# Four column buffers in the convolution input's place, and a finished chunk's squares one slot later, in a hybrid decoder block

## What was changed

The WAL buffers become four instead of two and lie where the convolution's transposed input UT is written later (the place has held x tiles in the front stage, so the first four loads wait for the last norm). The clearing of UT's two pad columns moves from the front to slot 45, after the last late ada product. Band 8 of the convolution weights no longer waits for the late columns. ScalarE's squares and GpSimd's power and scaling of a finished chunk move from the second to the third slot behind the chunk's end, and the tail transposes from the seventh to the eighth.

```diff
--- before.py
+++ after.py
@@ -176,7 +176,7 @@
 
 
 SK = 2
-TAIL_LAG = 7
+TAIL_LAG = 8
 BUDGET = [6.1, 6.1, 6.9, 6.9, 6.9]
 LN_SLOTS = 11
 GAP_COST = 2
@@ -352,7 +352,7 @@
         t4 = V(188.25 * KB, F32, 384, parts=4)
         hank = V(164.5 * KB, F32, 4, 256)
 
-        WAL = [V(o_AN + 8 * KB + i * 4096, F32, 1024) for i in range(2)]
+        WAL = [V(o_T + i * 4096, F32, 1024) for i in range(4)]
 
         WGA = [V((193 + 2 * i) * KB, BF16, 8, 128) for i in range(7)] + [V(145 * KB, BF16, 8, 128)]
         WOA = V(o_BW, BF16, 4, D)
@@ -383,7 +383,7 @@
         d_pk, d_cbc, d_lam, d_tab, d_scr, d_hank, d_cbb = [sem("d_" + n) for n in
                                                           ("pk", "cbc", "lam", "tab", "scr", "hank", "cbb")]
         d_wad = [sem("d_wad%d" % i) for i in range(8)]
-        d_wal = [sem("d_wal%d" % i) for i in range(2)]
+        d_wal = [sem("d_wal%d" % i) for i in range(4)]
         d_x = [sem("d_x%d" % i) for i in range(16)]
         d_wv, d_wglu, d_woc, d_woa, d_wout, d_fg = [sem("d_" + n) for n in ("wv", "wglu", "woc", "woa", "wout", "fg")]
         d_wqk = [sem("d_wqk%d" % i) for i in range(2)]
@@ -517,12 +517,13 @@
                 x_load(t)
             e.dma_start(out=CBB, in_=bass.AP(cb_d.tensor, 0, [[0, 128], [1, 512]])).then_inc(d_cbb, 16)
             for j in range(32):
-                if j >= 2:
-                    q.wait_ge(v_adl, j - 1)
+                if j >= 4:
+                    q.wait_ge(v_adl, j - 3)
                 else:
-                    q.wait_ge(v_xs1, 4)
+                    q.wait_ge(v_xs1, NT)
+                    q.wait_ge(v_ada, 16)
                 m = 16 + j
-                e.dma_start(out=WAL[j % 2], in_=wadaT_d[m * 128:(m + 1) * 128, :]).then_inc(d_wal[j % 2], 16)
+                e.dma_start(out=WAL[j % 4], in_=wadaT_d[m * 128:(m + 1) * 128, :]).then_inc(d_wal[j % 4], 16)
 
             for t in range(NT):
                 if t == 0:
@@ -589,9 +590,6 @@
                 if t == 11:
                     qk_load(1)
 
-            g.wait_ge(v_xs1, NT)
-            g.inc(e.memset(UT[:, :, 0:2], 0.0), g_z)
-
             def norm2_power(t):
                 g.wait_ge(v_tv2, t + 1)
                 half_power(rsB[:, t:t + 1], tvB[:, t:t + 1], 1, g_rs2)
@@ -604,8 +602,6 @@
                 g.wait_ge(d_w2[n % 2], 16 * (n // 2 + 1))
                 if n == 0:
                     g.wait_ge(p_v, NT)
-                if n == 8:
-                    g.wait_ge(v_adl, 33)
                 if n in BW_PREV:
                     g.wait_ge(p_f, NUM[("cv", BW_PREV[n], 0)] + 1)
                 w = W2[n % 2]
@@ -625,6 +621,10 @@
                     h = 2 if s_ == 20 else 3
                     g.wait_ge(p_f, NUM[("k", h - 2, 3)] + 1)
                     qk_load(h)
+                if s_ == 45:
+
+                    g.wait_ge(v_adl, 33)
+                    g.inc(e.memset(UT[:, :, 0:2], 0.0), g_z)
                 if nband < 10 and s_ == (10 + 4 * nband if nband < 8 else 30 + 2 * nband):
                     bands(nband)
                     nband += 1
@@ -644,8 +644,8 @@
                     g.own()
                     g.inc(e.tensor_tensor(out=oe[:, 0, :, 0:128], in0=oe[:, 0, :, 0:128], in1=oe[:, 1, :, 0:128],
                                           op=ALU.add), g_dd)
-                if s_ - 2 in ENDS:
-                    k = CH[ENDS[s_ - 2]]
+                if s_ - 3 in ENDS:
+                    k = CH[ENDS[s_ - 3]]
                     g.wait_ge(a_sqd, k + 1)
                     g.inc(e.tensor_scalar(out=TVQ[k % 3], in0=SSQ[k % 3], scalar1=1.0 / 128, scalar2=EPS, op0=ALU.mult,
                                           op1=ALU.add))
@@ -1236,9 +1236,9 @@
 
             def late_ada(j):
                 m = 16 + j
-                v.wait_ge(d_wal[j % 2], 16 * (j // 2 + 1))
+                v.wait_ge(d_wal[j % 4], 16 * (j // 4 + 1))
                 v.own()
-                v.inc(e.scalar_tensor_tensor(out=WAL[j % 2], in0=WAL[j % 2], scalar=1.0, in1=CBC, op0=ALU.mult, op1=ALU.mult,
+                v.inc(e.scalar_tensor_tensor(out=WAL[j % 4], in0=WAL[j % 4], scalar=1.0, in1=CBC, op0=ALU.mult, op1=ALU.mult,
                                              accum_out=CADA[:, m:m + 1]), v_adl)
                 if j == 31:
                     v.own()
```

## What the kernel has to compute

```python
def reference(x, c, ...):                      # x (8, 2048, 1024), c (8, 1024)
    c_act = silu(c)
    ada = c_act @ w_ada[0] + b_ada[0]          # 6 x 1024 columns
    sh1, sc1, gt1, sh2, sc2, gt2 = split(ada, 6)

    h = rmsnorm(x, norm1_g) * (1.0 + sc1) + sh1
    q, k, v, glu, gates = split(h @ w_in)      # 4 heads, q and k in two halves of 64, v 128 wide
    # per head: w = softmax(q1 k1 / 8 + bias) - lam * softmax(q2 k2 / 8 + bias), causal; a = w @ v
    a = rmsnorm(diff_attention(q, k, v, lam, rel_bias), attn_sub_g) * 0.8
    a = a @ w_o_attn

    u = u_lin * sigmoid(u_gate)                # glu, 512 wide
    u = causal_depthwise_conv(u, conv_w) + conv_b      # 31 taps
    cv = silu(layernorm(u)) @ w_o_conv + b_o_conv

    y = sigmoid(g_attn) * a + sigmoid(g_conv) * cv
    x = x + gt1 * (y @ w_out)
    h2 = rmsnorm(x, norm2_g) * (1.0 + sc2) + sh2
    fg, fu = split(h2 @ w_ffn_in)              # 2816 wide each
    x = x + gt2 * ((silu(fg) * fu) @ w_ffn_out)
    return rmsnorm(x, final_g)
```

## The kernel as it stood

| what | value |
|---|---|
| time, median of 3 (lowest) | 1148.82 us (1148.4) |
| the profiled execution's own time | 1149.65 us |
| its span, slowest core (all cores) | 1147.9 us (1141.5 to 1147.9) |
| mean granted TensorE clock of the cores | 0.981 to 0.986 |
| TensorE busy | 1011.3 us, 88% |
| VectorE busy | 600.5 us, 52% |
| ScalarE busy | 405.3 us, 35% |
| GpSimd busy | 254.8 us, 22% |
| w_adaT loads | 48 of 512 KB, 4.3 us from issue to landing |

### Profiler output for the unedited kernel

The page is one execution under the profiler, slowest core; times in us unless marked ns, Lnnn a source line. Parts: engine busy times, 40 slices in busy tenths (PEclk is TensorE's granted clock), DMA queues, the critical chain, the costliest instruction groups (busy, mean ns, idle before and its releaser), DMA issues.

```text
span 1147.9 us, 18822 instructions; the slowest of 8 cores (1141.5 to 1147.9 us)
## 1 busy us (share of the span) xinstructions
PE 1011.3 (88%) x6538; PEld 585.0 (51%) x6538; DVE 600.5 (52%) x1115; ACT 405.3 (35%) x692; POOL 254.8 (22%) x337
## 2 busy tenths in 40 slices
PE   0179988888876799999999899999999999999996
PEld 0144555555634354554444434444598744444885
DVE  6443776753585435445677653443454344444345
ACT  0366554456567556552233221111111022222012
POOL 2111584685551225321001010000000000001000
PEclk9999999899998899999999999999999999999999
DMA  8992355420130011608000654446432044547702
GB/s 260 277 243 49 118 154 161 127 71 12 25 55 1 11 20 18 103 1 204 35 1 1 174 98 75 79 81 120 94 59 52 1 111 92 110 106 133 129 38 111
DMA packets 23960, 103.55 MB, mean 90 GB/s; under 512 B 2839, under 2 KB 3900, under 8 KB 19388
## 3 DMA queue, kind: packets, MB, share of 16 engines
q0 software_dynamic: 8688, 49.81, 25.0%
q1 hardware_dynamic: 15180, 52.54, 14.2%
HBM read 142.18 MB, written 8.39 MB: 131 GB/s over the span
## 4 chain that ended last, share of the span: by engine, by line
PE 74%; DMA 6%; DVE 6%; issue 5%; ACT 4%; POOL 3%; SPq 1%; DVEq 0%; POOLq 0%; ACTq 0%
PE ps L979 13%; PE ps L965 13%; PE ps L969 13%; PE ps L894 5%; PE ps L861 4%; PE ps L921 4%; PE ps L802 4%; PE ps L828 3%; DMA mem<-w_adaT 3%; DMA mem<-x 3%; PE ps L868 2%; PE ps L750 2%; PE ps L899 2%; PE ps L834 2%; PE ps L776 2%
## 5 line engine op out<-in xcount | busy, mean ns | idle before, releaser
L1162 DVE SCALAR_TENSOR_TENSOR mem<-mem,ps 128x512 f32<-128x512 f32 (+1 forms) x224 | 154.0, 688 | 208.5 <-ACT mem L1142 147.1
L965 PE MATMUL ps<-mem 128*128 128x512 bf16 x704 | 166.3, 379 | 2.5 <-DVE mem L1165 2.5
L969 PE MATMUL ps<-mem 128*128 128x512 bf16 x704 | 166.3, 379 | 0.0
L979 PE MATMUL ps<-mem 128*128 128x256 bf16 x1408 | 155.3, 273 | 2.1 <-DVE mem L1162 2.1
L1038 ACT ACTIVATE mem<-ps 128x1024 bf16<-128x1024 f32 x112 | 113.9, 1024 | 103.0 <-PE ps L778 102.1
L1142 ACT ACTIVATE mem<-ps 128x512 f32<-128x512 f32 x88 | 52.6, 598 | 276.0 <-PE ps L965 276.0
L979 PEld LDWEIGHTS ps<-mem 128*128 128x128 bf16 x1408 | 137.3, 98 | 18.8 <-issue 3.0
L567 POOL TENSOR_TENSOR mem<-mem 128x1 f32<-128x1 f32 (+2 forms) x81 | 58.4, 721 | 316.3 <-DVE mem L1159 309.1
L965 PEld LDWEIGHTS ps<-mem 128*128 128x128 bf16 x704 | 68.7, 98 | 86.1 <-issue 3.7
L969 PEld LDWEIGHTS ps<-mem 128*128 128x128 bf16 x704 | 68.9, 98 | 83.1
L1165 DVE TENSOR_TENSOR mem<-mem 128x512 bf16<-128x512 bf16 (+5 forms) x194 | 96.4, 511 | 27.9 <-ACT mem L1041 11.8
(11 more groups left out here) (105 smaller groups left out, 1204.9 us busy)
## 6 DMA issues: line engine op xcount, KB each, us to landing
mem<-w_adaT SPq DMA_DIRECT2D x48, 512.0 KB, 4.3
mem<-w_ffn_in POOLq DMA_DIRECT2D x22, 1024.0 KB, 8.3
mem<-x SPq DMA_DIRECT2D x32, 512.0 KB, 13.5
mem<-w_ffn_out POOLq DMA_DIRECT2D x8, 1408.0 KB, 15.6
out<-mem SPq DMA_DIRECT2D x16, 512.0 KB, 2.8
mem<-w_gate POOLq DMA_DIRECT2D x16, 256.0 KB, 9.9
mem<-w_qk POOLq DMA_DIRECT2D x4, 512.0 KB, 9.2
mem<-w_glu POOLq DMA_DIRECT2D x1, 2048.0 KB, 23.2
```

Source lines behind the costliest of these rows:

```text
L965: i = e.matmul(bank(b), lhsT=w[:, kc, fi * 128:(fi + 1) * 128], rhs=H2[:, kc, tcx * 512:(tcx + 1) * 512], start=(kc == 0), stop=(kc == 7))
L969: i = e.matmul(bank(b + 1), lhsT=w[:, kc, 256 + fi * 128:384 + fi * 128], rhs=H2[:, kc, tcx * 512:(tcx + 1) * 512], start=(kc == 0), stop= ...
L979: i = e.matmul(bank(fo % 6)[:, 0:256], lhsT=ACTT[:, f, t * 128:(t + 1) * 128], rhs=WO[WO_AT[4 * hf + nq]][:, f, :], start=(f == 0), stop=( ...
L1162: return v.inc(e.scalar_tensor_tensor(out=out, in0=in0, scalar=sc, in1=in1, op0=op0, op1=op1), done)
```

## Measured

Run time stayed within half a per cent, down by 0.26%.

The changed kernel took 1145.82 us (median of 16 executions, 1144.75 to 1148.39), the kernel before 1149.32 us. The ratio is 0.9974 with a 95% interval of 0.9967 to 0.998: 3.0 us less, 2.3 to 3.8. Forecast were 1143 us, near 6 us less. Two of the 16 executions of the kernel before took 1293 and 1318 us; executions of this kind, in which the cores of one die show a lower granted clock, are left out of every ratio and mean here, and the gain of 3.0 us is the ratio's, not the 3.5 us between the two medians.

What follows compares the result with a forecast made beforehand. The prediction looked to TensorE's 17.7 us of waits on VectorE, 120 to 240 us after the span's start. It summed 1148.8 - 5 (loads) - 1 (squares) = 1143 us, with 1137 to 1149 us eight times in ten.

Steps and rivals of the forecast that it cites:

- The step that failed: First quarter of attention, late ada products: of VectorE's 9.0 us waiting for loads, 5 us was taken off the end.
- The squares, counted as 1 us: Chunk squares one slot later: most of ScalarE's 20.0 us of waits for GpSimd's sum should vanish, counted as 1 us.
- the prediction's strongest counter-case: Attention slots: engines meet each other's work elsewhere, two chunk epilogues collide on GpSimd, some 2 us each; about 1151 us.
- The clock: Granted clock 0.91 at 180 to 200 us: a steadier supply may give back some of this, counted as nothing.

## Looking back

### Why the prediction was right in direction and too large

**The cause of the gain is the depth of the buffers.** With four buffers and the old slots the kernel took 0.9976 of the time before (0.9966 to 0.9985), 2.8 of the 3.0 us that the whole change gave. With only two buffers in the new place, everything else as in the changed kernel, it took 0.9999 (0.9989 to 1.0009). The place and the start of the loads are worth nothing measurable. With two buffers VectorE waited 11.4 us (median of the cores; 10.1 in a second trace) for blocks of w_adaT, with four 0.

**The step that failed: how much of VectorE's waiting reaches the end.** The prediction took 9.0 us of waiting for loads on one core and counted 5 us of it, a little over half, as time off the end. With four buffers and the old slots all of this waiting disappeared, the last late product started 3.2 us earlier (236.4 to 233.2 us), and the time fell by 2.8 us: about three tenths of the 9.0 us, and a quarter of the 11.4 us. The rest turned into other waits. From the first scores of attention to the last late product VectorE's waits for other engines rose from 19.3 and 20.7 us (two traces of the kernel before, medians of the cores) to 27.2 us, and ScalarE's wait for GpSimd's sums rose from 22.8 to 26.8 us. The hint of a lower share was in the trace before: VectorE waited 6.8 us of the same stretch for TensorE's value matmuls (L802) and 2.3 us for its q and k matmuls (L828), so in part of the slots it was not the last to arrive. The rows of the kernel before, in the order of VectorE's list:

```profile
DVE mem L1241 <- DMA mem<-w_adaT: 9.0, 7, 3.2
DVE mem L1168 <- PE ps L802: 6.8, 4, 2.3
DVE mem L1165 <- ACT mem L1041: 3.5, 3, 2.3
DVE mem L1165 <- ACT mem L1038: 2.3, 2, 1.7
DVE mem L1168 <- PE ps L828: 2.3, 1, 2.3
```

The Trainium skill, Trainium Kernel Development and Optimization, Best Practices, says to double-buffer so that DMA and compute overlap. This trace shows the next question: two buffers did overlap, and still left VectorE waiting for 9 to 12 us on every core.

**The squares, counted as 1 us.** ScalarE's wait for GpSimd fell from about 23 to 4 us, as the prediction said, and its caution was sound: that large wait was worth little. With the squares, powers and transposes one slot later and the buffers of the kernel before it took 0.9994 (0.9985 to 1.0004), 0.7 us. On top of the four buffers it is the difference of 0.9974 and 0.9976, 0.2 us, with overlapping intervals; no gain is shown. The slot that the prediction set at about 2.4 us lasts 2.7 us here: the late products of slots 2 and 43 start at 122.9 and 235.1 us.

**The early gain is as large as forecast and only half of it reaches the time.** Three instructions serve as marks: the start of the last late product, of the statistics of the convolution's norm, and of the first attention gate. At the last late product the changed kernel is 6.9 us ahead in two traces of each kernel (236.3 to 229.4 us, medians of the cores). The prediction's 6 us would describe this point. On the way to the end:

- Between the norm statistics and the gates about 2 us are lost (a lead of 7.5 us becomes 5.5). All four traces of kernels with the later transposes need 202.7 to 203.6 us for the stretch, all four with the earlier ones 200.8 to 201.9. So it goes with the transposes' slot. Between these two marks TensorE's own waits are longer too: 31.4 and 31.5 us before (means of the cores), 32.9 and 32.8 us in the changed kernel, 32.7 and 33.0 us in the other two with the later transposes, 31.3 us with four buffers and the old slots, and 32.4 us where only the transposes are back in the old slot. The waits of core 0 that grew or appeared, before and then changed:

```profile
PE ps L802 <- DVE mem L1168: 2.6, 3, 0.9
PE ps L855 <- ACT mem L1075: 2.6, 2, 2.0
```

```profile
PE ps L855 <- ACT mem L1075: 4.2, 2, 2.3
PE ps L802 <- DVE mem L1168: 3.8, 5, 0.9
...
PE ps L855 <- DVE mem L1168: 1.7, 2, 1.0
```

  Why they grow is not settled, and a collision on GpSimd, the prediction's strongest counter-case, was not shown. Putting only the transposes back is no remedy, since TensorE then waits 2.6 us for GpSimd's scaling, and the kernel took 0.9996.
- The metric is the slowest core. Over the executions that count (29 of the kernel before, 16 of the changed one) the mean of the cores' spans fell from 1144.4 to 1140.8 us, 3.6 us. The fastest core gained 4.5 us (1141.1 to 1136.6), the slowest 3.1 us (1147.5 to 1144.3). In the first trace of the changed kernel cores 2 and 4 are already about 1 us late at the last late product. The cores part further where the granted clock does: from 300 to 320 us cores 2, 4 and 7 have 0.83, the others 0.91 or 1.00, and the former reach the norm statistics at 311.5 to 312.9 us, the latter at 308.7 to 309.5 us. That the clock is what parts them is not shown. These are that stretch on core 2 and on core 0 of the changed kernel (the clock is the third column from the end):

```profile
300.00:320.00 20.00, 15.14 (x103) 8.61 (x102) 15.54 (x27) 7.45 (x15) 10.47 (x13) 0.83 0.67 105
```

```profile
300.00:320.00 20.00, 16.02 (x128) 9.19 (x129) 17.86 (x34) 9.51 (x22) 11.48 (x17) 1.00 0.74 106
```

- A rest stays open. In the two pairs of traces the medians of the cores' spans are 6.0 and 6.3 us apart, the slowest cores 4.0 and 4.7 us. The two traced executions of the changed kernel were 4.3 us faster than those of the kernel before (1145.64 and 1143.94 against 1149.65 and 1148.49 us), where all executions together say 3.0 us. Single executions of the changed kernel lie between 1144.75 and 1148.39 us in the comparison, so two may be a favourable pick; that was not tested further.

**The clock.** The prediction counted nothing for it. Over the whole execution nothing came: the mean granted clock of the cores was 0.981 to 0.986 before and 0.982 to 0.986 after. In the stretch of the late products something did come, and it is part of the early lead. From the first scores of attention to the last late product, means of the cores, the stretch is 5.6 and 6.6 us shorter in the two pairs of traces; TensorE stands idle 3.9 and 3.6 us less there, and is busy 1.7 and 3.0 us less with nearly the same matmuls (two more of some 700), at a granted clock of 0.969 and 0.959 before and 0.988 and 0.991 after. This stretch on core 3, before and then changed:

```profile
115.80:237.00 121.20, 102.88 (x701) 64.75 (x702) 91.92 (x150) 62.12 (x117) 76.30 (x75) 0.97 0.51 142
```

```profile
114.90:229.60 114.70, 100.97 (x703) 64.40 (x704) 87.45 (x150) 63.43 (x117) 80.14 (x74) 0.99 0.48 141
```

Later the clock is lower than before: from 320 to 340 us it is 1.00 and 0.99 in the kernel before and 0.86 and 0.85 in the changed one (means of the cores). On core 3, before and then changed:

```profile
320.00:340.00 20.00, 15.48 (x118) 8.73 (x118) 16.73 (x52) 13.44 (x29) 13.69 (x21) 1.00 0.29 41
```

```profile
320.00:340.00 20.00, 13.56 (x89) 7.17 (x88) 15.58 (x48) 9.78 (x19) 12.16 (x17) 0.83 0.00 1
```

No run separates the clock from the waits, so what it is worth in the measured time stays open.

**The counter-case of 1151 us** did not come: the chain before did hang on the loads (20.5% of it from 120 to 240 us on the traced core), and in the changed kernel they are absent from the part of the chain's list that is shown.

### What to carry to other kernels

A wait of an engine that itself often waits for the bottleneck engine is worth a fraction of its length; here a quarter to three tenths of it reached the end. Two waits in the same stretch can hide each other, so a lead at an early mark (6.9 us together, 3.1 and 2.2 us alone) has to be followed by marks to the end, and on every core when the slowest core sets the time. Waits and clock of two kernels are compared between the same pieces of work, not between the same times. Where a step is moved a slot later, look at the step that consumes it: here it had to move too, or its waits ate the gain (0.9996 against 0.9976).

### What the runs showed of the hardware

The late products of one shape do not take one time: on the traced cores 1.22 us at the least, and 3.07 us at the most in the kernel before and 3.68 us in the changed one. The two slowest of the kernel before start at 155.02 and 200.42 us, each inside a band of the convolution weights that GpSimd computes. The timeline of the kernel before, GpSimd and then VectorE:

```profile
153.18 3.82 POOL L613 TENSOR_TENSOR mem<-mem 128x1536 bf16<-128x1536 f32 x1
```

```profile
155.02 3.07 DVE L1241 SCALAR_TENSOR_TENSOR mem<-mem 128x1024 f32<-128x1024 f32 x1
```

```profile
199.48 2.84 POOL L613 TENSOR_TENSOR mem<-mem 128x1536 bf16<-128x1536 f32 x1
```

```profile
200.42 2.98 DVE L1241 SCALAR_TENSOR_TENSOR mem<-mem 128x1024 f32<-128x1024 f32 x1 [2.15 <-DMA mem<-w_adaT]
```

Both products end 1.1 us after the band ends (158.09 against 157.00 us, 203.40 against 202.32 us), little less than the 1.22 us of a product alone: these rows look as if the product stood until the band was done.

The Trainium skill, GPSIMD Engine Reference, Specifications, says that GpSimd's SBUF interfaces are shared with VectorE and contend with VectorE instructions that have two SBUF inputs, as this product has. The trace agrees with it in the overlap of these rows; no kernel was run with the overlap taken away.
